# Causal mask and forget-gate terms as rows of the second query pass, in an eight-core decoder layer

**Profiler page.** One profiled execution on the slowest core, in us unless ns is written; L12 is line 12 of the kernel. 1 busy time (PEld: TensorE's weight loads), 2 busy tenths in 40 slices (PEclk: granted clock), 3 DMA queues, 4 the chain that ended last, 5 costly groups with the idle time before them and its releaser, 6 DMA issues.

```text
span 461.6 us, 8288 instructions; the slowest of 8 cores (457.4 to 461.6 us)
## 1 busy us (share of the span) xinstructions
PE 440.3 (95%) x3496; PEld 406.3 (88%) x3496; DVE 233.1 (50%) x415; ACT 169.0 (37%) x310; POOL 68.2 (15%) x78
## 2 busy tenths in 40 slices
PE   6799999989999999999999999988799999999997
PEld 6697999979888898988989988956499999999997
DVE  3795477667386486485753675738462111101101
ACT  3866352363263455466174155153152111100000
POOL 3005100000310310014954104006000000000000
PEclk9999999999999999999999999999999999999999
DMA  7965492510732582024214206499369999999700
GB/s 179 286 234 131 136 188 80 158 45 1 162 109 74 127 192 71 1 60 173 92 48 113 70 2 196 81 268 206 91 200 301 337 337 319 328 334 338 252 11 13
DMA packets 22197, 73.23 MB, mean 159 GB/s; under 512 B 3292, under 2 KB 4576, under 8 KB 22160
## 3 DMA queue, kind: packets, MB, share of 16 engines
q1 hardware_dynamic: 17152, 55.71, 39.9%
q0 software_dynamic: 4992, 16.99, 14.5%
q10 hardware_dynamic: 16, 0.00, 0.0%
HBM read 63.60 MB, written 9.09 MB: 157 GB/s over the span
## 4 chain that ended last, share of the span: by engine, by line
PE 70%; DVE 11%; ACT 6%; DMA 5%; issue 5%; POOL 1%; SPq 0%; DVEq 0%; ACTq 0%
PE ps L1755 12%; PE ps L1738 12%; PE ps L1327 10%; PE ps L1329 9%; PE ps L1328 9%; PE ps L1525 4%; PE ps L1506 3%; PE ps L1482 2%; DMA sb_raw<-x_all 2%; DMA sb_a<-cache_v,sb_rows 2%; DVE sb_norm L1069 2%; PE ps L1389 2%; PE ps L1368 2%; PE ps L1724 2%; DVE sb_w_lo L932 2%
## 5 line engine op out<-in xcount | busy, mean ns | idle before, releaser
L1327 PE MATMUL ps<-sb_w_hi,sb_h_hi 128*128 128x256 f32 (+3 forms) x240 | 68.7, 286 | 1.7 <-ACT sb_v L668 1.7
L1328 PE MATMUL ps<-sb_w_lo,sb_h_hi 128*128 128x256 f32 (+3 forms) x240 | 67.4, 281 | 0.0
L1329 PE MATMUL ps<-sb_w_hi,sb_h_lo 128*128 128x256 f32 (+3 forms) x240 | 67.3, 281 | 0.0
L1327 PE MATMUL ps<-sb_h_hi,sb_w_hi 128*128 128x348 f32 (+1 forms) x192 | 62.5, 326 | 0.0
L1328 PE MATMUL ps<-sb_h_lo,sb_w_hi 128*128 128x348 f32 (+1 forms) x192 | 61.9, 322 | 0.0
L1329 PE MATMUL ps<-sb_h_hi,sb_w_lo 128*128 128x348 f32 (+1 forms) x192 | 61.7, 321 | 0.0
L1738 PE MATMUL ps<-sb_h,sb_late 128*128 128x129 f32 x512 | 57.5, 274 | 0.0
L1755 PE MATMUL ps<-sb_u,sb_late 128*128 128x129 f32 x512 | 57.4, 274 | 0.0
L1738 PEld LDWEIGHTS ps<-sb_h,sb_late 128*128 128x128 f32 x512 | 57.3, 191 | 0.0
L1755 PEld LDWEIGHTS ps<-sb_u,sb_late 128*128 128x128 f32 x512 | 57.3, 191 | 0.0
L1327 PEld LDWEIGHTS ps<-sb_w_hi,sb_h_hi 128*128 128x128 f32 (+1 forms) x240 | 42.2, 176 | 5.0 <-ACT sb_v L668 1.9
(11 more groups left out here) (256 smaller groups left out, 726.2 us busy)
## 6 DMA issues: line engine op xcount, KB each, us to landing
sb_late<-w_late SPq DMA_DIRECT2D x64, 512.0 KB, 11.1
sb_raw<-w_first SPq DMA_DIRECT2D x22, 512.0 KB, 7.0
k_out<-sb_k POOLq DMA_DIRECT2D x8, 520.5 KB, 6.1
v_out<-sb_v POOLq DMA_DIRECT2D x4, 1024.0 KB, 6.3
sb_raw<-w_late SPq DMA_DIRECT2D x8, 512.0 KB, 4.2
sb_raw<-x_all SPq DMA_DIRECT2D x4, 521.0 KB, 9.1
sb_v<-x_all SPq DMA_DIRECT2D x4, 521.0 KB, 13.1
sb_cache<-w_v SPq DMA_DIRECT2D x1, 528.0 KB, 11.8
```

Source lines behind the costliest of these rows:

```text
L1327: pe.matmul(out, hi[0], hi[1], start=start, stop=False, skip_group_check=True)
L1328: pe.matmul(out, hi[0], lo[1], start=False, stop=False, skip_group_check=True)
L1329: return pe.matmul(out, lo[0], hi[1], start=False, stop=stop, skip_group_check=True)
```

**Starting point.**

| | us |
|---|---|
| median of 3 runs (lowest, highest) | 462.23 (461.71, 474.74) |
| profiled execution, its time | 463.35 |
| its span, slowest core (all cores 457.4 to 461.6) | 461.6 |
| TensorE busy | 440.3 (95%) |
| TensorE weight load busy | 406.3 (88%) |
| VectorE busy | 233.1 (50%) |
| ScalarE busy | 169.0 (37%) |

**Task.**

```python
# stick-breaking heads: strictly causal
z = einsum('bqhd,bkhd->bhqk', q, k) / sqrt(HEAD_DIM)
mask = (kpos < qpos)
log_keep = where(mask, log_sigmoid(-z), 0)
a = where(mask, exp(log_sigmoid(z) + after), 0)      # after: sum of later log_keep
# fox heads: causal incl. self, with cumulated forget gates C
s = einsum('bqhd,bkhd->bhqk', q, k) / sqrt(HEAD_DIM) + C[t] - C[s]
p = softmax(where(kpos <= qpos, s, NEG))
```

**Modification.** The second pass uses new tiles. `ql` holds the low queries three times (one for each row of 348 columns) in its first 64 partitions, and selectors in the other 64; `kx` holds the head's high keys in its first 64 partitions, and mask rows (and, for the fox heads, the high and low gates) in the other 64. The two passes of identity and selector are gone. ScalarE now copies the high keys into `kx` for each head (`keys_again`), and VectorE writes the low queries of a head with one wide operation in place of two, and for the fox heads sets the gate selector with one more (`queries_low`). Both tiles are single, so their writers wait for the former head's scores. The masks are built in six pieces and the query selectors in six more, on VectorE, before the first scores. In head 1, three of ScalarE's fill jobs run before the exponent in place of two.

```diff
+        def keys_again(n):
+            h = n % 2
+            if n:
+                act.wait_ge(s["z"], n)
+            act.wait_ge(s["ks_hi"], n + 1)
+            act.activation(b["kx"][0:HD, n // H_FOX, 0:TP], f(b["ks"][h * HD:(h + 1) * HD, h, 0:TP]), ACT.Copy).then_inc(s["kx"], 1)
...
-            first = 0 if fox or not h else 5 if n == 7 else 2
+            first = 0 if fox or not h else {1: 3, 7: 5}.get(n, 2)
...
         def keys_low(p, h):
             at, other = slice(h * HD, (h + 1) * HD), slice((1 - h) * HD, (2 - h) * HD)
-            dve.wait_ge(s["qs_hi"], 4 * p + 2 * h + 2)
-            for out in (at, other):
-                dve.tensor_tensor(b["qs"][out, h, 1, :], b["q"][at, p, 0:OWN], f(b["qs"][at, h, 0, :]), ALU.subtract
-                                  ).then_inc(s["qs_lo"], 1)
...
+        def queries_low(n):
+            p, h = n // 2, n % 2
+            at = slice(h * HD, (h + 1) * HD)
+            three_times = lambda x: x.unsqueeze(1).broadcast_to([HD, 3, OWN])
+            if n:
+                dve.wait_ge(s["z"], n)
+            dve.wait_ge(s["qs_hi"], 2 * n + 2)
+            dve.tensor_tensor(b["ql"][0:HD, :, :], three_times(b["q"][at, p, 0:OWN]), three_times(f(b["qs"][at, h, :])),
+                              ALU.subtract).then_inc(s["q_lo"], 1)
+            if n >= H_FOX:
+                g = n - H_FOX
+                dve.wait_ge(s["masks"], N_MASKS)
+                dve.wait_ge(s["q_lo"], low_queries(n - 1))
+                dve.tensor_scalar(b["ql"][HD:, :, :], f(b["ql"][HD:, :, :]), b["sel"][HD:, 0, g:g + 1], b["sel"][HD:, 1, g:g + 1],
+                                  ALU.max, ALU.min).then_inc(s["q_lo"], 1)
+
+        def mask(which, compare):
+            for row in range(3):
+                t0, t1 = row * ROW, min(TP, (row + 1) * ROW)
+                dve.tensor_scalar(b["kx"][HD:, which, t0:t1], ramp[HD:, t0:t1], b["own_col"][HD:, row:row + 1], NEG, compare, ALU.mult
+                                  ).then_inc(s["masks"], 1)
...
         def scores(n):
...
             pe.wait_ge(s["ks_lo"], n + 1)
-            pe.wait_ge(s["qs_lo"], 2 * n + 2)
+            pe.wait_ge(s["qs_hi"], 2 * n + 2)
+            for row in range(3):
+                t0, t1 = row * ROW, (row + 1) * ROW
+                pe.matmul(ps[:, row, 0:ROW], b["qs"][:, n % 2, :], b["ks"][:, n % 2, t0:t1], start=True, stop=False,
+                          skip_group_check=True)
+
+            pe.wait_ge(s["kx"], n + 1)
+            pe.wait_ge(s["q_lo"], low_queries(n))
+            if n == 0:
+                pe.wait_ge(s["masks"], N_MASKS)
             if fox:
                 pe.wait_ge(s["decay_lo"], 1)
+                pe.wait_ge(s["decay_hi"], 2)
             for row in range(3):
                 t0, t1 = row * ROW, (row + 1) * ROW
-                z = ps[:, row, 0:ROW]
-                for part in range(2):
-                    pe.matmul(z, b["qs"][:, n % 2, part, :], b["ks"][:, n % 2, t0:t1], start=(part == 0), stop=False)
-                last = pe.matmul(z, b["identb"][:, :], b["mask_fox" if fox else "mask_sb"][:, t0:t1], start=False,
-                                 stop=not fox)
-                if fox:
-                    g = n - NH // 2
-                    last = pe.matmul(z, b["sel"][:, g:g + 1].broadcast_to([P, P]), b["decay"][:, t0:t1],
-                                     start=False, stop=True)
+                last = pe.matmul(ps[:, row, 0:ROW], b["ql"][:, row, :], b["kx"][:, 1 if fox else 0, t0:t1], start=False, stop=True,
+                                 skip_group_check=True)
             last.then_inc(s["z"], 1)
```

More of the change, by code:

```diff
@@ L54 @@
 TZ = 3 * ROW
+ROWS = range(HD, P)
+GATE_LO = HD + 32
+MASK_ROWS = [r for r in ROWS if r % 32 >= H_FOX]
+FULL_ROW = MASK_ROWS[-1]
+N_MASKS = 9
 RAW = 4
@@ L81, with masked_queries, mask_rows, low_queries @@
 VALUE_TILES = [(0, 7), (1, 6), (0, 5), (1, 4), (0, 3), (1, 2), (0, 1), (1, 0), (1, NBLK - 1)]
+def masked_queries(row):
+    t0, t1 = row * ROW, (row + 1) * ROW
+    first, last = SEQ - CORES, SEQ - 1
+    hidden = [q for q in range(OWN) if first - CORES * q >= t1]
+    edge = [q for q in range(OWN) if q not in hidden and last - CORES * q >= t0]
+    return hidden, edge
+def mask_rows(own_col):
+    table = np.zeros((P, N_MASKS), np.float32)
+    table[:, 0:3], table[:, 3:6], table[:, 6:9] = -1.0, 2.0 * T, -1.0
+    for row in range(3):
+        hidden, edge = masked_queries(row)
+        for r, q in zip(MASK_ROWS, edge):
+            table[r, [row, 3 + row, 6 + row]] = own_col[q], q, q
+        if hidden:
+            table[FULL_ROW, [row, 3 + row, 6 + row]] = 2.0 * T, hidden[0], hidden[-1]
+        else:
+            table[FULL_ROW, [3 + row, 6 + row]] = edge[-1] + 1, OWN - 1
+    return table
+def low_queries(n):
+    return n + 1 + max(0, n + 1 - H_FOX)
 def key_jobs(p):
@@ L370, in attention_buffers @@
         w_hi=m.buf("w_hi", 2 * HALF + D, dtype=F32R), w_lo=m.buf("w_lo", 2 * HALF + D, dtype=F32R),
-        v=m.buf("v", 2, NBLK, GW), k=m.buf("k", T), ks=m.buf("ks", 2, TZ, dtype=F32R), qs=m.buf("qs", 2, 2, OWN, dtype=F32R), norm=m.buf("norm", NBLK * P), rstd=m.buf("rstd", T),
-        mask_sb=m.buf("mask_sb", TZ, dtype=BF16), mask_fox=m.buf("mask_fox", TZ, dtype=BF16),
-        decay=m.buf("decay", TZ, dtype=F32R), sel=m.buf("sel", H_FOX, dtype=F32R),
+        v=m.buf("v", 2, NBLK, GW), k=m.buf("k", T), ks=m.buf("ks", 2, TZ, dtype=F32R), qs=m.buf("qs", 2, OWN, dtype=F32R), ql=m.buf("ql", 3, OWN, dtype=F32R), norm=m.buf("norm", NBLK * P), rstd=m.buf("rstd", T),
+        kx=m.buf("kx", 2, TZ, dtype=F32R), sel=m.buf("sel", 2, H_FOX),
         a=m.buf("a", TZ), w=m.buf("w", 2, TZ), turned=m.buf("turned", NBLK, P), q=m.buf("q", PAIRS, NQ),
@@ L377, in attention_buffers @@
         blockones=m.buf("blockones", P), ntri=m.buf("ntri", P), later=m.buf("later", P), negones=m.buf("negones", 1),
-        identb=m.buf("identb", P, dtype=BF16), gate_tok=m.buf("gate_tok", NBLK, H_FOX),
+        gate_tok=m.buf("gate_tok", NBLK, H_FOX),
         rcol=m.buf("rcol", NBLK), rown=m.buf("rown", NQ), own_sq=m.buf("own_sq", NQ), q_sq=m.buf("q_sq", 2, NQ),
-        qk_gain=m.buf("qk_gain", 2), bias=m.buf("bias", 1), lf_new=m.buf("lf_new", 1), own_col=m.buf("own_col", 1),
+        qk_gain=m.buf("qk_gain", 2), bias=m.buf("bias", 1), lf_new=m.buf("lf_new", 1), own_col=m.buf("own_col", N_MASKS),
         page=m.buf("page", PAGES, dtype=I32), page_row=m.buf("page_row", 1, dtype=I32), page_f=m.buf("page_f", PAGES), part_i=m.buf("part_i", 2, dtype=I32),
@@ L394, in attention_semaphores @@
              "rstd rcol rown gate_chain gate_cap gate decay_sum "
-             "decay_hi decay_lo w_hi w_lo job act_empty dve_empty z e_done capped l_done softplus scanned x_done p_done "
+             "decay_hi decay_lo kx q_lo w_hi w_lo job act_empty dve_empty z e_done capped l_done softplus scanned x_done p_done "
              "mx nmx p_raw rden turn turn_act turn_dve pv o_moved o_summed q_sq q_norm q_done k_sq k_norm k_done ks_hi ks_lo "
-             "qs_hi qs_lo own_in front_v front_moved decay_zero masks o_sq2 o_part o_root on "
+             "qs_hi own_in front_v front_moved masks o_sq2 o_part o_root on "
              "rows cache_prod after dec_k weighed page_sum picked own_value dec_exp dec_cap dec_log "
@@ L488, in _ @@
             dve.memset(b["blockones"][:, :], 0.0).then_inc(s["copied"], 1)
-            dve.memset(f(b["sel"][:, :]), 0.0).then_inc(s["copied"], 1)
+            dve.memset(b["sel"][:, 0, :], 0.0)
+            dve.memset(b["sel"][:, 1, :], 1.0).then_inc(s["copied"], 1)
             dve.memset(b["norm"][:, T:], 0.0)
             dve.memset(f(b["ks"][:, :, TP:]), 0.0)
+            dve.memset(f(b["kx"][0:HD, :, TP:]), 0.0)
+            dve.memset(f(b["kx"][HD:, :, TP:]), NEG)
             dve.wait_ge(s["copied"], 2)
@@ L496, in _ @@
             dve.tensor_copy(b["part"][:, :], b["part_i"][:, 0:1]).then_inc(s["copied"], 1)
-            dve.tensor_copy(b["identb"][:, :], b["ident"][:, :])
             dve.memset(b["dec_t"][:, PAGES:, :], 0.0)
@@ L503, in _ @@
                 dve.tensor_tensor(b["pick"][:, :], b["pick"][:, :], rows[tile], ALU.add).then_inc(s["picked"], 1)
-            dve.tensor_copy(b["sel"][0:H_FOX, :], b["ident"][0:H_FOX, 0:H_FOX])
-            dve.tensor_copy(b["sel"][32:32 + H_FOX, :], b["ident"][32:32 + H_FOX, 32:32 + H_FOX])
+            for r in (HD, GATE_LO):
+                dve.tensor_copy(b["sel"][r:r + H_FOX, :, :], b["ident"][r:r + H_FOX, r:r + H_FOX].unsqueeze(1).broadcast_to(
+                    [H_FOX, 2, H_FOX]))
 def heads_sync(block, d, b, s):
@@ L588, in _ @@
                                 bass.IndirectOffsetOnAxis(ap=b["page_row"][0:PAGES, 0:1], axis=0)).then_inc(s["lf_in"], 16)
-        pool.memset(f(b["decay"][:, :]), 0.0).then_inc(s["decay_zero"], 1)
         pool.iota(ramp.bitcast(I32), [[1, TP]], base=0, channel_multiplier=0).then_inc(s["built"], 1)
@@ L689, in keys_high @@
```

(70 more changed lines are left out.)

**Effect.** Slower: a run takes 1.8% more time than it did.

The changed kernel took 472.25 us (469.67 to 481.93, 4 runs) against 462.47 us before (461.71 to 474.74, 4 runs), a ratio of 1.018 with a 95% interval of 1.010 to 1.027. That is slower beyond the noise, but the interval leaves open whether by more than 2%. Run once more on another chip, where the kernel before took 474.66 us, it took 478.3 us, a ratio of 1.004 (0.997 to 1.011), which is no clear difference. The forecast gain of 8.4 us came on neither chip. Some executions of any kernel are longer as a whole, with the cores of a die at a lower clock (here 481.93 and 474.74 us, later 491.65 us and nearly all on the chip of the first four experiments); the ratios leave them out, and on that chip such executions are compared with each other.

The account below looks back on a forecast made before the run. The prediction took TensorE as the bound in the stage of heads. Passes saved 11.5 us, less 0.7, 1.9 and 0.5 us given back, made 8.4 us, so 462.2 us would become about 453.8 us, range 450.5 to 458.0.

Parts of the forecast that it names:

- The passes taken out, 72 of 0.16 us, 11.5 us: Stage of heads: 0.48 us saved in each of 8 stick-breaking heads, 0.96 us in each of 8 fox heads.
- At full granted clock: Stage of heads: TensorE is the bound, its slices at nine tenths or more, at full granted clock.
- 0.5 us for small waits in odd heads and at the transposes: Odd heads and transposes: an allowance of 0.5 us, taken off the saving, for small waits.
- ScalarE's 17 us of copies hidden in its idle time: 16 new copies of 1.07 us; in even stick-breaking heads they fall into idle time before the exponent, 28.6 us over eight heads.
- The first scores wait 2.3 us for VectorE, and the copy adds 0.7 us there: First scores: already waiting 2.3 us for VectorE; the high-key copy delays ScalarE's next key split, giving back about 0.7 us.
- The gather in the last heads takes back 1.9 us: Last heads: value gather holds TensorE 2.1 us, ends by DMA time; about 1.9 us saved before it becomes longer waiting.
- The strongest way to the other side: Before every score group: key copy and wide low-query operation come late, hold TensorE about 1 us a head, 16 us, giving 467.

Follow-up runs that it names:

- the first four experiments: Changed kernel without 15 of 16 copies, 479.22 us; kernel before with copies added, 487.44; changed kernel with two gaps filled, 479.52; with head 1's value evictions as before, 483.34.

**Why the prediction was wrong.**

The forecast was 453.8 us with a range of 450.5 to 458.0; measured were 472.25 us against 462.47 us before. The main cause: the time that TensorE no longer spent on passes turned into waits for ScalarE's and VectorE's copies of the transposed weights out of PSUM. These copies stood in their engines' order behind the new copies of the keys and the split of the next pair's keys into high and low parts. TensorE's waits for them grew from 3.1 to 9.1 us on core 5, and behind the longest ones its granted clock fell to 1.2 GHz for 3.4 us or more.

- The passes taken out, 72 of 0.16 us, 11.5 us: right. TensorE has 72 instructions fewer, and where no wait was new, the distance from one head's scores to the next shortened by that much (head 3 by 0.5, heads 10 and 13 by 1.0 us on core 5).
- "At full granted clock", taken as a constant: wrong. On core 5 two stretches of 3.4 us at half clock are new, behind the waits after heads 3 and 7. The distances there grew by 2.1 and 2.5 us, the waits by 1.5 and 1.8 us, and 0.5 and 1.0 us of passes had gone; that leaves 1.1 and 1.7 us for the clock. On core 0, with stretches of 6.8 us, it leaves 2.6 and 2.8 us. With matmuls put into the two gaps and nothing else moved, no core had half clock there. A stretch at half clock behind a wait of 2.4 us was in the kernel before too, at 313 us on core 5 and near there on 7 of 8 cores.
- "0.5 us for small waits in odd heads and at the transposes": the term that failed most. It was 6.0 us on core 5, in the waits for the copies of the transposes alone. The sum closes between the first and the last score group of core 5: 10.6 us of passes, less 7.4 us of waits (8.1 before, 15.5 after), less 2.1 us as an estimate for 4.2 us more at half clock, leaves 1.1; 0.9 was measured. It accounts for cores 0 to 3 as well. There the waits grew by 7.6, 8.5, 11.2 and 10.2 us and the time at half clock by 17.1, 10.6, 6.9 and 14.1 us. The same sum gives a loss of 5.5, 3.2, 4.0 and 6.6 us; the measured one was 4.5, 3.3, 5.3 and 7.6.
- ScalarE's 17 us of copies hidden in its idle time: wrong. The idle time that was counted lies before the exponent; in an odd head the copy stands behind it, in an unbroken run of ScalarE work whose end TensorE waits for. Added to the kernel before, with all its passes kept, the copies cost 4.0 us (487.4 against 483.5 us).
- What the estimate did not see at all: the score group was not only cost, it was cover. TensorE issues it while the other engines move the transposes out. With 15 of the 16 copies left out the kernel was only 4.2 us faster than the one before (479.2 against 483.5 us), and some 1.9 us of that came from evicting head 1's values sooner. After head 3, where 0.48 us of passes had gone, TensorE still waited 0.50 us longer than before.
- The first scores wait 2.3 us for VectorE, and the copy adds 0.7 us there: misread. The wait of 2.3 us stands ahead of head 14's scores, at 313 us, and did not grow; the first scores of core 5 began at 62.2 us after and 63.8 us before. No run shows the 0.7 us.
- "The gather in the last heads takes back 1.9 us": not as put. The wait for the gather on core 5, 1.2 us before, is gone after the change, and one of 1.9 us for VectorE is new ahead of head 15's scores. That the amounts agree is luck.
- The strongest way to the other side was drawn as copies that hold TensorE about 1 us a head in front of the score groups, 467 us. No wait of that kind shows. What waited was the last transpose and the value product behind the group, and the clock was not in it.

The order of the engines' work decides it in heads 3 and 7: with only the second key split moved behind the copies of the transposes there, the waits and the half clock behind them went, and the kernel took 474.5 us against 478.3 us for the changed kernel on the same chip. That is 3.8 us of what was missing; it only brought the time back to that of the kernel before, 474.7 us. The page "TensorE: Matmul & The Clock Gate" of the Trainium skill says, in its section "Architectural detail: the array is 16× 32×32, not 1× 128×128", that ScalarE and VectorE take their instructions strictly first in, first out. The trace agrees: on core 5 ScalarE's copy of head 3's transposes began at 136.25 us, right behind the key split, although these transposes had ended by 134.26 us.

Left open is why the waits grew more on cores 0 to 3, whose spans became 5.5 to 14 us longer on the first chip while cores 4 to 7 lost 0.6 us at most. The whole time at half clock was 18 to 31 us on cores 0 to 3, against 14 to 18 on the others. Much of the rest is in two heads. The distance of head 13 was 26.1 to 27.5 us on cores 1 to 3, against 22.7 on core 5, and that of head 10 was 16.7 to 20.9 us on cores 0 to 3, against 15.0. In head 10 ScalarE or VectorE stood for 5.6 to 8.0 us while a gather ran; core 0, 246 to 274 us:

```profile
DVE sb_k L1008 <- remote: 5.6, 1, 5.6
...
PE ps L1464 <- DVE sb_o_part L1328: 1.5, 1, 1.5
```

In the kernel before ScalarE stood for 2.7 to 4.4 us there on cores 0 to 3, and it held no matmul. No run took the gather away, so its part was not measured; nor was the part of the waits after heads 9 and 13.

**What to carry to other kernels.**

A matmul that runs while another engine empties PSUM is cover as well as cost: before it is taken out, read for each stage how long the next TensorE instruction's input still needs, and count only what exceeds it as saved. Idle time of an engine, summed over a kernel, says nothing on whether a new operation fits; walk the engine's order at the place of the new operation up to the next one that TensorE waits for. And where a gap of TensorE grows, price the clock behind it too, here 1.1 to 2.8 us on top of waits of 2.4 to 2.7 us.

**What the runs showed of the hardware.**

- Half clock came behind short waits, and not always. After head 3, two waits of 1.46 and 0.91 us with one short transpose between them were followed by 3.4 or 6.8 us at 1.2 GHz on all 8 cores of the first chip, and on 5 of 8 on each of two others. With waits of 0.50 and 0.91 us (most copies left out) it was 4 of 8, with 0.91 us alone (the kernel before) none, and with the gaps filled by matmuls none. The page "TensorE: Matmul & The Clock Gate" of the Trainium skill says, in its section "What's actually happening", that the clock gate is set by how busy TensorE has been of late. The trace agrees: 0.50 in 139 to 142 us behind the waits, 1.00 with the gaps filled.
- There is a third granted clock, 0.81. It came on two of three chips, much of it in the dense MLP stage: in stretches of 15 us, or of 45 to 76 us, at the same times on two neighbouring cores. On the first chip the MLP ran at 1.00 on all 8 cores. Core 5 of the changed kernel without 15 of its copies, then core 5 of the changed kernel on the first chip (the first count is TensorE's matmuls):

```profile
344.00:418.00 74.00, 74.00 (x558) 74.00 (x557) 13.05 (x39) 11.72 (x42) 0.00 (x0) 0.81 0.91 287
```

```profile
340.00:419.00 79.00, 79.00 (x709) 78.98 (x708) 13.10 (x39) 9.90 (x36) 0.00 (x0) 1.00 0.99 319
```

These stretches cost about as much as the clock is lower: from the last score group to the end took 153.8 us with 75 us at 0.81, and 146.2 us with 45 us of it (core 2), against 139.5 us with none (and 6 us at half clock). In the kernel before, the mean clock of cores 4 to 7 was 0.92 to 0.94 on the chip where it took 483.5 us, against 0.99 to 1.00 on the first, at 462.5 us. So a good part of the distance between chips is this clock.
